# Forming the low part of each weight unit on GpSimd in a two-layer hybrid decoder step

## The edit

GpSimd forms `wlo` at the start of its own pass over each unit, VectorE no longer does; the first one moves between GpSimd's `start()` and `constants()`. The waits and the semaphores stay the same.

```diff
@@ VectorE
-            def lo(u):
-                if u >= len(PLAN.units):
-                    return
-                dve.wait_ge(S("w_hi"), u + 1)
-                TT(wlo[:, u % 2, :], wst[:, u % 2, :], whi[:, u % 2, :].bitcast(F32), ALU.subtract)\
-                    .then_inc(S("w_split"), 1)
@@ VectorE, unit_begin(u)
                 if kind == "f1" and k or kind == "f2" and k == 0:
                     h1_rest(u - 1)
-                lo(u + 1)
@@ VectorE
-            lo(0)
@@ GpSimd
+            def lo(u):
+                if u >= len(PLAN.units):
+                    return
+                pool.wait_ge(S("w_hi"), u + 1)
+                pool.tensor_tensor(wlo[:, u % 2, :], wst[:, u % 2, :], whi[:, u % 2, :].bitcast(F32), ALU.subtract)\
+                    .then_inc(S("w_split"), 1)
+
             start()
+            lo(0)
             constants()
             for item in PLAN.order:
                 if item[0] == "d":
+                    if item[2] == 0:
+                        lo(item[1] + 1)
                     for key in PLAN.ends[item]:
                         unit_end(key)
```

## The computation

```
def trunk(x, ...):
    for l in range(2):
        h = rmsnorm(x, gl[0])
        mix = even_mixer(h, ..., w_in_even, w_out_even) if l == 0 else odd_mixer(h, ..., w_in_odd, w_out_odd)
        x = x + rmsnorm(mix, gl[1])
        h = rmsnorm(x, gl[2])
        x = x + rmsnorm(square(relu(h @ w_ff1[l])) @ w_ff2[l], gl[3])
# w_in: 1024 x (3072 + 8), w_out: 1024 x 1024, w_ff1: 1024 x 4096, w_ff2: 4096 x 1024
```

## The kernel as it stood

| | us |
|---|---|
| median of 3 (lowest, highest) | 3178.01 (3158.68, 3179.05) |
| profiled execution: own time, span | 3180.48, 3178.8 |
| TensorE matmuls busy | 2886.8 (91%) |
| VectorE busy | 1517.9 (48%) |
| ScalarE busy | 1164.2 (37%) |
| GpSimd busy | 217.0 (7%) |

### Its profile

The page is one execution under the profiler, slowest core; times in us unless marked ns, Lnnn a source line. Parts: engine busy times, 40 slices in busy tenths (PEclk is TensorE's granted clock), DMA queues, the critical chain, the costliest instruction groups (busy, mean ns, idle before and its releaser), DMA issues.

```text
span 3178.8 us, 41754 instructions
## 1 busy us (share of the span) xinstructions
PE 2886.8 (91%) x17557; PEld 2575.0 (81%) x17557; DVE 1517.9 (48%) x2293; ACT 1164.2 (37%) x1870; POOL 217.0 (7%) x353
## 2 busy tenths in 40 slices
PE   5898889877999998899999998998999889999995
PEld 4677789765888875888999997997877668899995
DVE  3543654355455544534444445334544445644444
ACT  3353434365444252434233324334333124422222
POOL 4001100010000000010000000010000000000001
PEclk7898989897999998989999999898999889999998
DMA  3342222132232232345332332353424454333232
GB/s 112 99 157 80 71 65 84 56 94 73 74 93 73 73 96 86 119 126 164 93 94 73 100 105 84 107 161 105 119 81 130 93 100 126 103 94 102 90 95 96
DMA packets 365354, 313.64 MB, mean 99 GB/s; under 512 B 11153, under 2 KB 338859, under 8 KB 365168
## 3 DMA queue, kind: packets, MB, share of 16 engines
q1 hardware_dynamic: 334400, 203.45, 22.7%
q0 software_dynamic: 30768, 107.53, 10.8%
HBM read 256.02 MB, written 54.91 MB: 98 GB/s over the span
## 4 chain that ended last, share of the span: by engine, by line
PE 76%; ACT 9%; DVE 8%; issue 4%; DMA 3%; POOL 0%; ACTq 0%; DVEq 0%; POOLq 0%
PE dense L452 64%; PE mixer L452 10%; DVE wlo L1305 1%; DMA out_dram<-arena 1%; DVE ffh L1350 1%; DMA wst<-in_w_ff_dram 1%; DVE hf L1433 1%; ACT whi L903 1%; DMA arena<-proj 0%; ACT L1018 0%; DVE hlo L1429 0%; PE mixer L516 0%; DVE arena L1701 0%; ACT arena L1211 0%; ACT L1221 0%
## 5 line engine op out<-in xcount | busy, mean ns | idle before, releaser
L452 PE MATMUL dense<-hhi,whi 128*128 128x272 f32 (+1 forms) x3072 | 869.3, 337 | 44.2 <-DVE wlo L1305 12.7
L452 PE MATMUL dense<-hlo,whi 128*128 128x272 f32 (+1 forms) x3072 | 840.0, 328 | 0.0
L452 PE MATMUL dense<-hhi,wlo 128*128 128x272 f32 (+1 forms) x3072 | 839.2, 328 | 0.0
L1305 DVE TENSOR_TENSOR wlo<-wst,whi 128x1024 fp32r<-128x1024 f32 x384 | 469.8, 1224 | 370.5 <-ACT whi L903 369.9
L452 PEld LDWEIGHTS dense<-hhi,whi 128*128 128x128 f32 x3072 | 529.3, 194 | 109.3 <-issue 44.3
L903 ACT ACTIVATE whi<-wst 128x1024 fp32r<-128x1024 f32 x384 | 404.2, 1053 | 468.6 <-PE dense L452 441.5
L452 PEld LDWEIGHTS dense<-hhi,wlo 128*128 128x128 f32 x3072 | 525.6, 193 | 44.4
L452 PEld LDWEIGHTS dense<-hlo,whi 128*128 128x128 f32 x3072 | 528.6, 193 | 39.8 <-issue 0.7
L452 PE MATMUL dense<-h1hi,whi 128*128 128x272 f32 (+1 forms) x1536 | 431.7, 336 | 14.8 <-DVE h1lo L1322 5.2
L452 PE MATMUL dense<-h1hi,wlo 128*128 128x272 f32 (+1 forms) x1536 | 422.8, 330 | 0.0
L452 PE MATMUL dense<-h1lo,whi 128*128 128x272 f32 (+1 forms) x1536 | 421.8, 329 | 0.0
(11 more groups left out here) (354 smaller groups left out, 2294.1 us busy)
## 6 DMA issues: line engine op xcount, KB each, us to landing
wst<-in_w_ff_dram SPq DMA_DIRECT2D x256, 512.0 KB, 3.9
wst<-in_w_in_even_dram SPq DMA_DIRECT2D x48, 512.0 KB, 3.8
wst<-in_w_in_odd_dram SPq DMA_DIRECT2D x48, 512.0 KB, 3.9
proj<-ffh POOLq DMA_DIRECT2D x48, 272.0 KB, 2.4
proj<-ffh POOLq DMA_DIRECT2D x48, 256.0 KB, 2.3
arena<-proj POOLq DMA_DIRECT2D x8, 1536.0 KB, 9.7
xl<-xd POOLq DMA_DIRECT2D x32, 272.0 KB, 3.2
wst<-in_w_out_even_dram SPq DMA_DIRECT2D x16, 512.0 KB, 4.1
```

Of the source, the lines that this page charges most:

```text
L452: return pe.matmul(out, lhsT, rhs, start=start, stop=stop)
L1305: TT(wlo[:, u % 2, :], wst[:, u % 2, :], whi[:, u % 2, :].bitcast(F32), ALU.subtract)\
```

## A guess before measuring

The prediction took TensorE to bound the kernel and summed 3178 - 45 (mixers) + 15 (late low parts) + 12 (queue behind stores) = 3160 us, with a range of 3090 to 3270 us.

## On the chip

The edit cost 2.2% of the run time.

| | us |
|---|---|
| before, median of 4 runs (lowest, highest) | 3171.7 (3158.7, 3179.1) |
| after, median of 4 runs (lowest, highest) | 3239.8 (3235.8, 3242.6) |
| ratio after to before, 95% interval | 1.0218 [1.0178, 1.0259] |
| profiled execution after: own time, span | 3240.2, 3238.5 |

The change makes the kernel 2.2% slower. The experiments are set against later runs of the kernel before: a median of 3176.5 us in 13 runs for the first four, 3177.4 us in 18 for the last two.

The account below looks back on a forecast made before the run.

Parts of the forecast that it names:

- TensorE bounds the kernel, and VectorE's subtraction hardly lay on the path: Whole kernel: TensorE busy 2886.8 us, 76% of the chain; VectorE's subtraction 1%, waited for 13 times, 15.3 us.
- GpSimd would take 2.5 to 3.0 us for 1024 columns: Each low part: GpSimd's subtraction, estimated from its tensor_tensor over 512 elements, against 1224 ns on VectorE.
- The dense stages would stay as they are: Wide and narrow dense units: the subtraction fits in the 3.6 and 3.1 us left, so no change.
- 15 us for low parts that were already late: Units between mixers: some with late low parts wait 1.5 to 2 us longer, about 15 us lost.
- 45 us back from the mixers: Where mixers run between units: VectorE's queue loses 1.2 us in each of about 130 units, 45 us gained.
- 12 us for the queue behind the stores of states: GpSimd's queue: low parts stand behind 31.8 us of waits for mLSTM state stores, perhaps 12 us lost.
- The strongest way to the other side: GpSimd takes 3.5 us or more, narrow units stretch 0.4 to 1 us: 3280 us; slower by over 1%, chance 0.32.

## Afterwards

### Why the prediction was wrong

**The outcome in one line.** The kernel became 2.2% slower (ratio 1.0218 [1.0178, 1.0259], 3239.8 us against 3171.7). Of this, by three kernels that undo one thing after another: with the wait for stored mLSTM states moved behind two low parts it took 3224.7 us (15 us back); with GpSimd writing instead of subtracting for about as long, 3190.1 us (34.5 us back, VectorE no longer held); with the writing cut to 1.2 us, 3157.3 us (32.8 us back, the low part no longer late). That last kernel is 20 us faster than before (3177 us in the runs beside these), so the sum is -20 + 33 + 34.5 + 15 = +62.5 us. The two main causes are of about equal size: the low part is formed later, and VectorE stands still while GpSimd reads SBUF. The forecast was -45 + 15 + 12 = -18 us. Of the 80.5 us between the two, 34.5 us are the held VectorE, which had no term, 25 us the gain in the mixers, 18 us the late low parts and 3 us the stores. The range of 3090 to 3270 us held the result, by luck: its slow side had been argued from another cause.

**TensorE bounds the kernel, and VectorE's subtraction hardly lay on the path.** Right. TensorE's busy time rose by 5.2 us of 59.7 us, and taking VectorE's 470 us away was worth 20 us in the best case.

**GpSimd would take 2.5 to 3.0 us for 1024 columns.** Right, at the lower edge: 2.40 us median, 2.50 us mean; it was scaled from GpSimd's multiply over 512. The Trainium skill ("GPSIMD Engine Reference", section 3.1, Elementwise — side-by-side cycle accounting) gives a ratio of 1.96 to VectorE for a float32 `tensor_tensor` of 2048. The trace agrees: 2.40 to 1.22 us is 1.96.

**The dense stages would stay as they are.** Right for the wide group: the last wide feed-forward lost 1.5 us over 64 units, as 2.5 us fit in the 3.6 us left of a period of 6.02 us. For the narrow group only partly, with 3.1 us left of 5.59 us: it fits where ScalarE does nothing else, and fails in units where ScalarE first has other work. In one unit of the narrow input product ScalarE first had a step of a norm (0.66 us), a table load (1.28 us) and a copy (0.60 us); the high part began 3.3 us after the start of the unit before, in both kernels, and the gap ahead of the unit was 0.03 us before and 1.2 us after.

**15 us for low parts that were already late.** Too small by half, and this is one failed step: the term was mis-sized. Cutting the hand-over from about 2.3 to 1.2 us gave 32.8 us. TensorE waited for the low part 13 times before and 28 times with the reload moved, 40.9 us in all. The forecast lengthened the waits that were there, and left out units whose slack was under 1.2 us and that did not wait yet: before, 20 units began within 0.15 us of their low part and 31 more within 1.2 us; after, 46 began within 0.15 us. About a third of the 33 us is not waiting at all but slower matmuls: TensorE's busy time fell by 11.2 us from the longer writes to the shorter, with 404 us instead of 430 at the lower clock. A hand-over that came about 1.1 us later in the kernel before, without a read of GpSimd's, cost 44 us, the slower start included.

**45 us back from the mixers.** This term failed too, by 25 us; put right alone, it takes the sum from -18 to +7 us. The mixer waits of TensorE sum to 190.4 us before, to 191.6 us after and to 191.2 us even in the kernel with short writes; the largest sum put down to a step of VectorE in a mixer stayed at 21.2 us in 9 times. So VectorE's low parts were not what the mixers waited for; that the waits are the length of each mixer step itself is likely, and no run tested it. A freed VectorE was worth 20 us in all, with the slower start already taken off. In the profiled runs, 14.2 us apart, 6.2 us of this were idle time of TensorE and 8.0 us its busy time; why the clock was higher (0.937 against 0.934) stays open.

**VectorE held by GpSimd's reads, which had no term.** This is the largest failed step; put right alone, it takes the sum from -18 to +16.5 us. The sum took VectorE's other instructions as unchanged. They took 202.7 us more (1331.3 us against 1128.6 in sum), mostly because those with two SBUF inputs that started inside GpSimd's subtraction ended 0.55 to 0.6 us after it. Most of that fell into VectorE's idle time, and 34.5 us reached the end. Two stages have most of it: in the wide feed-forward of layer 0, beside mLSTM steps, the kernel with the subtraction lost 6.6 us and the one with writes of about the same length gained 6.0 us, and in the last two parts of layer 1's narrow feed-forward, beside a norm, 10.3 us were lost with the subtraction and 0.4 us with writes. The forecast had seen GpSimd's multiply vary from 1263 to 2202 ns beside a busy VectorE, and read it as a cost to GpSimd only. The Trainium skill ("SBUF — State Buffer", section Who interferes with whom) states the rule: a VectorE instruction with two SBUF inputs contends with a GpSimd instruction that reads SBUF, whichever starts first holds the port, and one with a single SBUF input does not, outside VectorE's two-port modes, which a copy can enter. The trace agrees: the addition into `ssum` took 2.10 us inside against 0.71 us outside, `accA<-dense,accA` 0.70 us in both, and a copy from SBUF to SBUF 2.2 to 2.6 us inside (3 times) against 0.44 us outside. The same section says that a GpSimd instruction that only writes does not hold a two-input one; with writes alone the addition into `ssum` took 0.708 us.

**12 us for the queue behind the stores of states.** Right in mechanism and near in size: 15 us came back when the reload was moved. Two low parts had stood there for 10.2 and 17.4 us after their high part was ready.

**The strongest way to the other side.** It was named as a GpSimd that takes 3.5 us and stretches every narrow unit. That did not happen, at a mean of 2.50 us; the slow side came from more units with little slack, and from VectorE.

What stays open: the split of 34.5 and 32.8 us depends on the order of undoing, as the held VectorE and the late low parts feed each other. Putting GpSimd's subtraction behind VectorE's, with no matmul waiting for it, cost 56 us by itself, but that kernel also loaded weights later. At the ninth unit every kernel that let GpSimd take part in the hand-over lay behind the kernel before, by 6.5 to 13.2 us; this was read from the traces and not undone. With the short writes it was made up before the output product of layer 0, which that kernel began 2.7 us ahead.

### What to carry to other kernels

Work that hands a buffer to the bounding engine is priced by the units whose slack is smaller than the added latency, not by those that already wait; count the distances from "ready" to "needed" for all of them (here 51 of 384 were under 1.2 us, and 13 waits stood in the list). Before an elementwise step with SBUF inputs goes from VectorE to GpSimd, ask which of VectorE's remaining instructions have two SBUF inputs, or are copies from SBUF to SBUF, and sit on a chain: here those that started inside GpSimd's instruction stood still until it ended, and that cost 34.5 us. And an engine that issues loads and waits for stores in order is a poor place for a step with a deadline: here the queue alone cost 15 us behind stores, and the first units began some 8 us later where it no longer ran ahead.

### What the hardware showed

- A VectorE addition with two SBUF inputs and a GpSimd subtraction exclude each other. A VectorE addition of 512 columns (0.69 us free) that started inside a GpSimd subtraction ended 0.55 us after it, and one of 544 columns (0.72 us free) 0.58 us after it, whether it had started 0.1 or 1.9 us into it. In the other order GpSimd pays: where VectorE's subtraction `h1lo` was still running as the subtraction began (91 times), it took 2.72 us on the mean, against a least value of 2.34 us.
- Writes alone on GpSimd leave VectorE's additions untouched (0.706 us before, 0.708 us beside writes of 0.96 us), at 0.96 us for 1024 float32 columns, against 2.40 us for the subtraction. They do not leave its copies from SBUF to SBUF untouched: 5 copies `ssum<-sq` that started inside such writes took 0.99 us, the other 11 took 0.44 us.
- What a late hand-over costs is more than the wait: with hand-overs 1.1 us shorter TensorE waited 20.0 us less and was busy for 11.2 us less; the lower of its two clocks (1.2 GHz) was granted for 404 us and not for 430.
- The two stores of one head's mLSTM state (one of 1 MB, one of 1024 single numbers) kept GpSimd waiting for 15.8 and 14.6 us until both had landed. The median to landing was 9.5 us for the first and 16.1 us for the second, of 4 KB only, against 2.4 us for a store of 272 KB of activations.
